# Seven products of half the tokens in the first feed-forward of a two-block kernel

## The chip, the core and the metric

The kernel runs on one core of one Trainium2 chip, in one launch. The metric is the device time in microseconds; lower is better. TensorE is written PE, its weight loads PEld, VectorE DVE, ScalarE ACT, GpSimd POOL, and SyncE, which issues the DMAs of the weights, SP.

## The reference, cut to what matters

256 tokens of width 1024, float32. Block one has two layers, each a mixer and a gated feed-forward; the change is in the feed-forward of layer 0. The scales, shifts and gates `sh`, `sc`, `g` are modulation vectors: products of one row `cs` with large matrices.

```python
def swiglu(h, w_gate, w_up, w_down):                     # 1024 -> 2816 -> 1024
    return (jax.nn.silu(h @ w_gate) * (h @ w_up)) @ w_down

for l in range(DEPTH):                                   # DEPTH = 2
    if l == N_A_LAYERS:                                  # keys and values ahead of layer 1
        kv_mod = cs @ kv_mod_w + kv_mod_b
        kv = shared_kv(x, kv_mod[:, :D], kv_mod[:, D:], kv_norm, w_kv)
    mod = cs @ mod_w[l] + mod_b[l]                       # six vectors a layer
    ...                                                  # mixer: recurrence (0), attention (1)
    h = modulate(rmsnorm(x, norm_ffn[l]), sh_f, sc_f)
    x = x + g_f[:, None, :] * swiglu(h, ffn_w_gate[l], ffn_w_up[l], ffn_w_down[l])
return rmsnorm(x, final_norm)
```

A second block (a recurrent mixer, pooling, attention, then 16 experts) follows and isn't touched.

## The kernel before

Everything is held transposed: a column is 128 features by 256 tokens. A weight is cut into tiles of 128 x 128; 16 tiles are one chunk of 1 MB, one DMA. All chunks lie in DRAM in the order of use. SP (`sync_program`, L2908 on) loads them in that order into six slots of a ring, and the refill of a slot waits until the chunk in it has been released: by PE (`freed`) when it starts the next chunk, or by DVE (`freed_v`) for a chunk of a modulation vector. The order on each engine is written out by hand, each engine's program in a function of its own, with semaphores between them.

**Modulation vectors.** `mod_vectors` (in `tensor_program` and in `vector_program`) makes a vector from four chunks. Each step takes one chunk: DVE multiplies two 128 x 1024 halves by a scalar and adds them to an accumulator. Two steps into the next vector PE sums the accumulator over partitions (`add_partitions`, eight products of one column) and one step later DVE adds the bias. Both engines call `steps(...)` at the same places, since the chunks lie in the one order of all weights. Eight vectors (32 steps) are made in the first feed-forward, one in the second.

**The plain feed-forward** (`ffn`, PE L784 on, DVE L2181 on). For each of 22 columns `f` PE makes gate and up with 8 products of 128 x 128 weights by 256 tokens each, and then takes one modulation step (`fill(f)`). ACT takes tanh of gate, DVE makes the column of `hid` with two operations, then does its own step. The two constant loads that ACT issues stand behind column 2, and the loads of the attention's bias rows behind column 15. Down has 8 columns of 22 products each; ten modulation steps lie behind its first six columns (`early_down`). DVE updates the residual column by column, scales it and adds up squares for the next norm.

**Seven products** (`seven_products`, `ffn_of_sevens`) are used in layer 1 before the change. Two columns by two input tiles by two halves of the tokens form a block; four tiles times 256 tokens (eight products of 128 tokens) become seven products of 128 tokens, of sums of weight tiles and of sums of token halves, accumulated in two banks. For that
- DVE makes four sums of each block's weight tiles, a chunk of four blocks at a time (`weight_sums`: 128 x 1024 and two of 128 x 512, in two buffers; the sums for chunk c + 2 are made once the products of chunk c are done);
- DVE makes sums of the token halves, once for h (`seven_h`) and once for each pair of `hid` (`half_sums`);
- ACT copies the first product out of its bank (`first_product`), and DVE puts the seven together (`join`: four operations) for each group, which is gate or up of two columns, or two columns of down.

Of a chunk PE first does the three products a block that need only raw weights, waits for `seven_w`, and does the other four. Groups take three pairs of banks in turn. Layer 1 does columns 0 and 1 plainly (column 0 works on the unnormalised h), ten pairs by sevens, six columns of down by sevens (`SEVEN_COLS`) and two plainly. Its one modulation vector has a step behind each of the first four pairs.

Of the kernel before, what the change touches and what calls it, by code (L numbers as in the profile page):

```python
# [114 lines left out]
SEVEN = (1,)  # L115
BLOCKS = 4
PLAIN = 2
PAIRS = (KF - PLAIN) // 2
SEVEN_COLS = 6
DOWN_BLOCKS = KF // 2  # L120
GROUP_BANKS = ((5, 4), (0, 1), (2, 3))
N_GROUPS = len(GROUP_BANKS)
# [4 lines left out]
PADS = 2 * (TPC // 2)  # L127

# [18 lines left out]
def hid_before(layer):  # L147

    return sum(PLAIN if i in SEVEN else KF for i in range(layer))


def res_before(norm):

    return sum(KD - SEVEN_COLS * (i in (2 * layer + 1 for layer in SEVEN)) for i in range(norm))


# [36 lines left out]
def early_down(n):  # L193

    return share(n, KD - 2, 8 * PER_VECTOR - KF) if n < KD - 2 else 0
# [396 lines left out]
def tensor_program(e, m, s, feed):  # L592
# [191 lines left out]
    def ffn(layer, norm_in, h_at, norm_out, fill, fill_down):  # L784
        for f in range(KF):
            for half, (name, sem) in enumerate((("gate", s.ffn_gate), ("up", s.ffn_up))):
                b = 2 * (f % 2) + half
                if f >= 2:
                    e.wait_ge(s.ffn_hid, KF * layer + f - 1)
                else:  # L790
                    e.wait_ge(s.xT, 8 * norm_in + 5 + b)
                if f == 0:
                    scaled_column(f"ffn_{name}{layer}", f, B[b], norm_in, None if half else NORMED[f"scaled_ffn{layer}"], sem)
                    continue
                out = B[b][:, 0:T]
                for k in range(KD):
                    if f == 1 and half == 0:
                        e.wait_ge(s.h, h_at + k + 1)
                    w = feed.tile(f"ffn_{name}{layer}", k, f)
                    if k < KD - 1:  # L800
                        fed(out, w, hT[:, k, :], k == 0, False)
                    else:
                        mm(out, w, hT[:, k, :], False, True).then_inc(sem, 1)
            fill(f)

        def free(n):
            if n < 2:
                e.wait_ge(s.ffn_hid, KF * layer + KF - 1)
            elif n < 4:
                e.wait_ge(s.ffn_hid, KF * layer + KF)  # L810
        residual(f"ffn_down{layer}", KF, lambda k: m.hid[:, k, :], norm_out, lambda k: e.wait_ge(s.ffn_hid, KF * layer + k + 1), free, fill_down)

    def seven_products(name, blocks, columns, part, sums, banks, first, last, before_block=lambda b: None):
# [7 lines left out]
        for run in runs:  # L821
            for i in run:
                b = blocks[i]
                before_block(b)
# [18 lines left out]
    def ffn_of_sevens(layer, norm_in, h_at, norm_out, fill):  # L843
        for f in range(PLAIN):
            for half, (name, sem) in enumerate((("gate", s.ffn_gate), ("up", s.ffn_up))):
                b = 2 * f + half
                e.wait_ge(s.xT, 8 * norm_in + 5 + b)
                if f == 0:
                    scaled_column(f"ffn_{name}{layer}", f, B[b], norm_in, None if half else NORMED[f"scaled_ffn{layer}"], sem)
                    continue  # L850
                for k in range(KD):
                    if half == 0:
                        e.wait_ge(s.h, h_at + k + 1)
# [5 lines left out]
        at = SEVEN.index(layer)  # L859
        groups = JOINED0 + at * (2 * PAIRS + SEVEN_COLS // 2)  # L860
        for p in range(PAIRS):
            for half, name in enumerate(("gate", "up")):
                g = 2 * p + half
                if g == 0:
                    e.wait_ge(s.seven_h, HALVES0 + at + 1)
                if g >= N_GROUPS:
                    e.wait_ge(s.joined, groups + g - N_GROUPS + 1)
                elif g:
                    e.wait_ge(s.ffn_hid, hid_before(layer) + g)
                seven_products(f"ffn_{name}{layer}", range(KD // 2), [PLAIN + 2 * p] * (KD // 2), lambda k, t: hT[:, k, t * P:(t + 1) * P],  # L870
                               m.h_sums, lambda n: GROUP_BANKS[g % N_GROUPS], lambda b: b == 0, lambda b: b == KD // 2 - 1)
            fill(p)
        todo = [(b, n) for n in range(0, SEVEN_COLS, 2) for b in range(DOWN_BLOCKS)]
        pair = [None]

        def banks(n):
            return GROUP_BANKS[(2 * PAIRS + n // 2) % N_GROUPS]

        def before_block(b):
            if b == 0:  # L880
                pair[0] = 0 if pair[0] is None else pair[0] + 1
                e.wait_ge(s.joined, groups + 2 * PAIRS - N_GROUPS + 1 + pair[0])
            if pair[0] == 0:
                e.wait_ge(s.seven_hid, HIDDEN0 + at * DOWN_BLOCKS + b + 1)
        for i in range(0, len(todo), BLOCKS):
# [2198 lines left out]
```

## Time and profile before

| | |
|---|---|
| median of 3 runs | 1649.24 us (1648.6 to 1650.08) |
| the profiled execution | 1648.98 us |
| its span, first to last instruction | 1647.1 us |
| busy PE / PEld / DVE / ACT / POOL | 1460.3 / 1135.2 / 700.7 / 277.8 / 69.3 us |
| first feed-forward | about 165 to 407 us of the span |
| second feed-forward | about 508 to 720 us |
| mean granted clock | 0.941, and 1.00 in both feed-forwards |

The page gives the busy time of each engine and, in tenths, how it lies over 40 equal slices of the span (41.2 us each). PE is busy nearly throughout, so its busy share doesn't show by itself who sets the pace: a timeline of the other engines in a stretch does. The last quarter of the span, the experts, is bound by the DMAs of weights.

### The profile page before, as it was taken

How to read it: one execution, taken by the hardware profiler on the slowest of the kernel's cores; microseconds unless marked ns; L12 is line 12 of the kernel's file. 1: busy time of each engine (PE TensorE's matmuls, PEld its weight loads, DVE VectorE, ACT ScalarE, POOL GpSimd, SP SyncE). 2: the span in 40 equal slices, each digit the busy share in tenths (PEclk: the TensorE clock that was granted, in tenths of full speed). 3: DMA queues.
4: the chain of work that ended last, by engine and by line, in shares of the span. 5: the costliest groups of instructions: out<-in, count | busy, mean ns of one | idle time of the engine just before them, and what ended most of it. 6: DMA issues, size and time to landing. Idle time of an engine off the chain costs nothing.

```text
span 1647.1 us, 27182 instructions
## 1 busy us (share of the span) xinstructions
PE 1460.3 (89%) x11854; PEld 1135.2 (69%) x11854; DVE 700.7 (43%) x1449; ACT 277.8 (17%) x668; POOL 69.3 (4%) x101
## 2 busy tenths in 40 slices
PE   6999999999999999999898899999987666667665
PEld 4888888888789999988777677887853222223222
DVE  3976544444346998556645742334211000000001
ACT  3142100000332000013423423220200000000001
POOL 0041000000000000000111103000000000000000
PEclk8999999999999999999999999999998778777777
DMA  9846777877334554443100002325999999999996
GB/s 388 341 148 244 308 307 276 337 284 278 140 110 160 213 222 164 170 154 128 53 27 27 27 27 77 128 104 221 390 367 420 421 419 420 420 421 420 419 420 286
DMA packets 57926, 407.09 MB, mean 247 GB/s; under 512 B 6216, under 2 KB 8520, under 8 KB 9168
## 3 DMA queue, kind: packets, MB, share of 16 engines
q1 hardware_dynamic: 52976, 383.01, 58.7%
q10 hardware_dynamic: 4832, 22.33, 3.4%
q8 instruction: 94, 1.54, 0.4%
q14 instruction: 24, 0.20, 0.0%
HBM read 404.26 MB, written 1.06 MB: 246 GB/s over the span
## 4 chain that ended last, share of the span: by engine, by line
PE 62%; DMA 23%; DVE 10%; ACT 2%; issue 1%; SPq 1%; POOL 1%; DVEq 0%; POOLq 0%
PE bank L597 61%; DMA arena<-weights 13%; DMA weight_ring<-weights 7%; DVE arena L1983 3%; DVE arena L1989 3%; DMA residual_T<-weights 2%; ACT arena L1534 1%; DVE arena L2150 1%; PE bank L604 1%; DVE arena L1986 1%; SPq L2920 1%; POOL arena L2823 1%; DVE ies_modulation_rows_rstd L2576 0%; DMA arena<-x 0%; ACT L1534 0%
## 5 line engine op out<-in xcount | busy, mean ns | idle before, releaser
L597 PE MATMUL bank<-normed_T,weight_ring 128*128 128x256 f32 (+1 forms) x2208 | 487.3, 369 | 5.4 <-ACT arena L1534 2.4
L597 PE MATMUL bank<-arena 64*64 64x64 f32 (+6 forms) x5182 | 415.7, 305 | 72.1 <-DMA arena<-weights 52.4
L597 PEld LDWEIGHTS bank<-normed_T,weight_ring 128*128 128x128 f32 x2208 | 395.6, 191 | 60.1 <-ACT arena L1534 5.3
L597 PEld LDWEIGHTS bank<-arena 64*64 64x64 f32 (+4 forms) x5182 | 307.5, 148 | 171.4 <-DMA arena<-weights 67.3
L597 PE MATMUL bank<-arena,weight_ring 128*128 128x256 f32 (+2 forms) x1662 | 345.9, 357 | 1.4 <-DVE arena L1989 0.9
L597 PEld LDWEIGHTS bank<-arena,weight_ring 128*128 128x128 f32 x1662 | 292.4, 190 | 35.2 <-DVE arena L1989 1.3
L1534 ACT ACTIVATE arena<-bank 128x256 f32<-128x256 f32 (+4 forms) x291 | 107.7, 372 | 980.9 <-PE bank L597 631.5
L1989 DVE SCALAR_TENSOR_TENSOR ies_modulation_rows_rstd<-ies_modulation_rows_rstd,bank 128x256 f32<-128x256 f32 x32 | 13.5, 421 | 276.7 <-ACT ies_modulation_rows_rstd L1534 150.6
L1989 DVE SCALAR_TENSOR_TENSOR arena<-weight_ring,silu_c,arena 128x1024 f32<-128x1024 f32 x77 | 98.9, 1284 | 2.4 <-DVE arena L1989 0.4
L1983 DVE TENSOR_TENSOR arena<-bank,arena 128x256 f32<-128x256 f32 (+2 forms) x173 | 63.6, 396 | 55.3 <-PE bank L597 42.9
L597 PE MATMUL bank<-weight_ring,arena 128*32 128x256 f32 (+1 forms) x576 | 58.4, 473 | 20.5 <-DMA weight_ring<-weights 20.5
L1534 ACT ACTIVATE arena<-arena 128x256 f32<-128x256 f32 (+4 forms) x125 | 57.5, 490 | 105.1 <-DVE arena L1983 63.4
L597 PE MATMUL bank<-arena,ies_modulation_rows_rstd 128*32 128x256 f32 x640 | 55.5, 494 | 20.4 <-DMA arena<-weights 15.8
L1989 DVE SCALAR_TENSOR_TENSOR arena<-arena,bank 128x256 f32<-128x256 f32 x65 | 27.4, 421 | 105.9 <-PE bank L597 76.4
L2823 POOL TENSOR_TENSOR arena<-arena 128x256 f32<-128x256 f32 (+5 forms) x71 | 57.1, 813 | 304.6 <-ACT arena L1534 165.2
L1983 DVE TENSOR_TENSOR arena<-arena 128x256 f32<-128x256 f32 (+3 forms) x143 | 59.0, 428 | 8.1 <-ACT arena L1534 3.9
L597 PEld LDWEIGHTS bank<-weight_ring,arena 128*32 128x32 f32 (+1 forms) x576 | 23.7, 132 | 52.5 <-DMA weight_ring<-weights 27.6
L597 PEld LDWEIGHTS bank<-arena,ies_modulation_rows_rstd 128*32 128x32 f32 x640 | 21.7, 134 | 50.9 <-DMA arena<-weights 28.3
L2793 DVE COPY ies_modulation_rows_rstd<-bank 128x256 f32<-128x256 f32 x16 | 6.8, 424 | 116.7 <-PE bank L597 116.7
L1989 DVE SCALAR_TENSOR_TENSOR arena<-arena 128x128 f32<-128x128 f32 (+3 forms) x118 | 53.4, 499 | 3.3 <-ACT arena L1534 1.9
L597 PE MATMUL bank<-weight_ring,ies_modulation_rows_rstd 128*32 128x256 f32 (+1 forms) x416 | 38.2, 507 | 15.3 <-DMA weight_ring<-weights 13.0
L1983 DVE TENSOR_TENSOR arena<-arena,bank 128x512 f32<-128x512 f32 (+1 forms) x44 | 28.9, 661 | 48.8 <-PE bank L597 48.5
(159 smaller groups left out, 802.3 us busy)
## 6 DMA issues: line engine op xcount, KB each, us to landing
weight_ring<-weights SPq DMA_DIRECT2D x239, 1024.0 KB, 6.7
arena<-weights SPq DMA_DIRECT2D x110, 1024.0 KB, 27.4
arena<-weights ACTq DMA_DIRECT2D x14, 1024.0 KB, 21.7
normed_T<-weights SPq DMA_DIRECT2D x7, 1024.0 KB, 27.8
residual_T<-weights SPq DMA_DIRECT2D x7, 1024.0 KB, 27.9
arena<-packed ACTq DMA_DIRECT2D x1, 2721.5 KB
arena<-bias_by_distance ACTq DMA_DIRECT2D x2, 1024.0 KB, 18.2
arena<-x SPq DMA_DIRECT2D x1, 1024.0 KB, 5.1
```

What stands on the lines that cost most here:

```text
L597: return e.matmul(out, lhsT, rhs, start=start, stop=stop, skip_group_check=True)
L604: return e.transpose(out, in_, ident[0:n, 0:n])
L1534: return e.activation(out, in_, f, **kw)
L1983: return e.tensor_tensor(out, a, b, op)
L1986: return e.tensor_scalar(out, a, s1, s2, op0, op1) if s2 is not None else e.tensor_scalar(out, a, s1, None, op0)
L1989: return e.scalar_tensor_tensor(out=out, in0=a, scalar=sc, in1=b, op0=op0, op1=op1)
L2150: e.reciprocal(m.rg[:, o], m.rg[:, o]).then_inc(s.gate_sig, 1)
L2793: e.tensor_copy(m.ye, B[3][:, 0:QW]).then_inc(s.e_y, 1)
L2823: return e.tensor_tensor(out, a, b, op)
L2920: e.dma_start(m.slots[slot], dram["weights"][c]).then_inc(s.filled[slot], 16)
```

## The change

Both layers now run one `ffn`, whose work is laid down by `plan`: two plain columns, then ten pairs. A unit is a plain column (gate and up) or one half (gate or up) of a pair: 22 units. `Counts` holds where each semaphore stands. Layer 0 takes a modulation step behind every unit (22), one behind each chunk of down but the first (8), and two behind column 6 of down. In layer 1 the vector's steps lie behind units 0, 2, 4, 6 and 8. The half chunk of padding ahead of the sevens moves from layer 1 to layer 0. The product for the bias rows goes to bank 6. The diff, cut to its core (the removed functions are those printed above):

```diff
-SEVEN = (1,)
+BANKS = ((0, 1), (2, 3), (5, 4))
+def plan(layer):
+    items = [(0, 1), (1, 1)]
+    while items[-1][0] + items[-1][1] < KF:
+        f = sum(items[-1])
+        items += [(f, 2)]
+    return items
...
+        self.units = [(i, half, f, n) for i, (f, n) in enumerate(self.items) for half in range(n)]
...
-def early_down(n):
-    return share(n, KD - 2, 8 * PER_VECTOR - KF) if n < KD - 2 else 0
+def early_down(c):
+    left = 8 * PER_VECTOR - len(COUNTS[0].units)
+    return 2 if c == DOWN_CHUNKS else share(c, DOWN_CHUNKS, left - 2)
+def last_steps(u):
+    return u % 2 == 0 and u < 2 * PER_VECTOR + 2
...
# tensor_program
+        def bank_free(u):
+            i, _, _, n = n_.units[u]
+            if n == 1:
+                e.wait_ge(s.ffn_hid, n_.hid + i + 1)
+            else:
+                e.wait_ge(s.joined, n_.joined + n_.group(u) + 1)
+        for u, (i, half, f, n) in enumerate(n_.units):
+            banks = BANKS[u % len(BANKS)]
+            if u >= len(BANKS):
+                bank_free(u - len(BANKS))
+            if n == 2:
+                if n_.group(u) == 0:
+                    e.wait_ge(s.seven_h, HALVES0 + layer + 1)
+                seven_products(f"ffn_{('gate', 'up')[half]}{layer}", range(KD // 2), [f] * (KD // 2), ...)
+                fill(u)
+                continue
...
+        for c in range(DOWN_CHUNKS):
+            some = todo[c * BLOCKS:(c + 1) * BLOCKS]
             seven_products(f"ffn_down{layer}", [b for b, _ in some], [n for _, n in some], ...)
+            fill_down(c)
...
+            if n == SEVEN_COLS:
+                fill_down(DOWN_CHUNKS)
...
+    feed.pad()
+    ffn(0, NORM_FFN0, ffn0_fill, lambda c: steps(early, early_down(c)))
...
     last = mod_vectors(10)
-    feed.pad()
-    ffn_of_sevens(1, NORM_FFN1, 4 * KD, NORM_FINAL, lambda p: steps(last, p <= PER_VECTOR))
+    ffn(1, NORM_FFN1, lambda u: steps(last, last_steps(u)), lambda c: None)
...
# vector_program
+        for u, (i, half, f, n) in enumerate(n_.units):
+            banks, g = BANKS[u % len(BANKS)], n_.group(u)
+            if n == 2:
+                e.wait_ge(s.seven_sum, n_.sums + g + 1)
+                sums_for_unit(u + 2)
+                if half:
+                    e.wait_ge(s.ffn_tanh, n_.hid + i + 1)
+                    link(stt(m.sig_, m.sig_, 1.0, m.joined[0], ALU.add, ALU.mult))
+                join(banks, half)
+                if half:
+                    stt(m.hid[:, f:f + 2, :], tiles(m.sig_, T), 0.5, tiles(m.joined[1], T), ALU.mult, ALU.mult).then_inc(s.ffn_hid, 1)
+                    e.wait_ge(s.ffn_hid, n_.hid + i + 1)
+                    hidden_sums(f // 2)
+                fill(u)
+                continue
...
                 while done[0] < len(ends) and ends[done[0]] <= stop:
                     e.wait_ge(s.seven_sum, ends[done[0]])
                     sums_for(done[0] + 2)
+                    fill_down(done[0] - n_.groups)
                     done[0] += 1
...
+    ffn(0, NORM_FFN0, NORM_KV, lambda u: steps(early, 1), keys_norm, lambda c: steps(early, early_down(c)))
...
+    ffn(1, NORM_FFN1, NORM_FINAL, weigh, lambda: shift_column(col("zero").to_broadcast([P, KD])))
```

## Rows read from the trace of the kernel before

**Rows 1.** Page of before: busy time, and tenths of 40 slices of the span.

```profile
PE 1460.3 (89%) x11854; PEld 1135.2 (69%) x11854; DVE 700.7 (43%) x1449; ACT 277.8 (17%) x668; POOL 69.3 (4%) x101
...
PE   6999999999999999999898899999987666667665
...
DVE  3976544444346998556645742334211000000001
```

**Rows 2.** Table by stretch: length, busy PE, PEld, DVE, ACT, POOL; clock; DMA.

```profile
178.95:324.00 145.05, 145.05 (x701) 127.55 (x700) 64.15 (x84) 8.13 (x21) 0.00 (x0) 1.00 0.82 322
522.40:647.40 125.00, 124.90 (x1116) 124.73 (x1117) 110.16 (x207) 10.28 (x28) 0.00 (x0) 1.00 0.54 200
```

**Rows 3.** Waits of DVE from 172 to 407: us in total, times, longest.

```profile
DVE arena L1989 <- PE bank L597: 53.9, 21, 2.6
DVE residual_T L1989 <- PE bank L597: 41.7, 8, 8.1
```

**Rows 4.** Timeline, first feed-forward: start, us, engine, line, tiles, shapes, count [idle].

```profile
206.79 0.42 DVE L1989 SCALAR_TENSOR_TENSOR arena<-arena,bank 128x256 f32<-128x256 f32 x1 [2.62 <-PE bank L597]
...
213.69 0.42 DVE L1989 SCALAR_TENSOR_TENSOR arena<-arena,bank 128x256 f32<-128x256 f32 x1 [2.62 <-PE bank L597]
...
213.49 1.84 PE L597 MATMUL bank<-packed_consts,arena 128*128 128x1 f32 x16
```

**Rows 5.** Timeline of PE, second feed-forward: first products of two units, one between.

```profile
528.85 0.61 PE L597 MATMUL bank<-normed_T,weight_ring 128*128 128x128 f32 x4
...
541.36 0.61 PE L597 MATMUL bank<-normed_T,weight_ring 128*128 128x128 f32 x4
```

**Rows 6.** Timeline of DVE, second feed-forward: one pair with a modulation chunk.

```profile
544.39 1.23 DVE L1983 TENSOR_TENSOR arena<-weight_ring 128x1024 f32<-128x1024 f32 x1 [0.24 <-DVE arena L1989]
...
546.99 1.53 DVE L1983 TENSOR_TENSOR arena<-bank,arena 128x256 f32<-128x256 f32 x4
548.61 1.23 DVE L1983 TENSOR_TENSOR arena<-weight_ring 128x1024 f32<-128x1024 f32 x1
...
555.24 2.60 DVE L1989 SCALAR_TENSOR_TENSOR arena<-weight_ring,silu_c,arena 128x1024 f32<-128x1024 f32 x2
558.08 1.23 DVE L1983 TENSOR_TENSOR arena<-weight_ring 128x1024 f32<-128x1024 f32 x1 [0.24 <-DVE arena L1989]
```

**Rows 7.** Timeline of DVE: the first operation of a modulation vector.

```profile
229.63 0.75 DVE L1986 TENSOR_SCALAR arena<-weight_ring,silu_c 128x1024 f32<-128x1024 f32 x1
```

**Rows 8.** Timeline of DVE: after the normalisation, first and second feed-forward.

```profile
171.64 0.15 DVE L2188 COPY arena<-bank 128x1 f32<-128x1 f32 x1
...
514.74 1.22 DVE L1983 TENSOR_TENSOR arena<-weight_ring 128x1024 f32<-128x1024 f32 x1
...
522.36 1.22 DVE L1983 TENSOR_TENSOR arena<-weight_ring 128x1024 f32<-128x1024 f32 x1
```

**Rows 9.** Timeline of DVE: residual updates of the last two columns of down.

```profile
397.43 0.48 DVE L1989 SCALAR_TENSOR_TENSOR residual_T<-bank,modulation,residual_T 128x256 f32<-128x256 f32 x1 [4.29 <-PE bank L597]
...
406.92 0.48 DVE L1989 SCALAR_TENSOR_TENSOR residual_T<-bank,modulation,residual_T 128x256 f32<-128x256 f32 x1 [8.11 <-PE bank L597]
```

**Rows 10.** DMA issues at 523, 219, 183, 190, 279: count, KB, median landing.

```profile
weight_ring<-weights SPq DMA_DIRECT2D x1, 1024.0 KB, 4.7
...
weight_ring<-weights SPq DMA_DIRECT2D x2, 1024.0 KB, 5.9
...
weight_ring<-weights SPq DMA_DIRECT2D x2, 1024.0 KB, 9.5
...
weight_ring<-weights SPq DMA_DIRECT2D x2, 1024.0 KB, 10.4
...
weight_ring<-weights SPq DMA_DIRECT2D x2, 1024.0 KB, 8.6
```

**Rows 11.** ACT's DMA queue, 180:215 and 270:310: packets, MB, share of engines.

```profile
q10 hardware_dynamic: 288, 2.92, 19.9%
...
q10 hardware_dynamic: 2080, 2.10, 15.1%
```

More of the change, by code:

```diff
@@ L127 @@
 PADS = 2 * (TPC // 2)
+def plan(layer):
[4 more added lines that the diff above has]
+    return items
+PLANS = [plan(0), plan(1)]
 def down_segments():
@@ L780, in tensor_program, with seven_products @@
                 mm(B[n - 4][:, 0:T], w, z, False, True).then_inc(s.res, 1)
[L784 to L813, printed above, removed]
+    def seven_products(name, blocks, columns, part, sums, banks, first, last, before_block=lambda b, n: None):
         w, slot, fill = feed.sevens_tiles(name, blocks, columns)
@@ new lines, in ffn @@
+        gates = 0
+        for u, (i, half, f, n) in enumerate(n_.units):
+            banks, g = BANKS[u % len(BANKS)], n_.group(u)
+            if n == 2:
+                first_product(g, n_.sums + g + 1, banks[0])
+            if n == 2 and half == 0:
+                e.wait_ge(s.ffn_hid, n_.hid + i)
+                e.wait_ge(s.joined, n_.joined + g + 1)
+                act(m.sig_, m.joined[0], ACT.Tanh, scale=0.5).then_inc(s.ffn_tanh, 1)
+            elif f == 0:
+                e.wait_ge(s.normed, NORMED[f"gate{layer}"] + 1)
+                act(m.sig[0], m.gate_in, ACT.Tanh, scale=0.5).then_inc(s.ffn_tanh, 1)
+            elif n == 1:
+                e.wait_ge(s.ffn_gate, n_.gate + sum(k == 1 for _, k in n_.items[:i]) + 1)
+                e.wait_ge(s.ffn_hid, n_.hid + i - (f == 1))
+                act(m.sig[f % 2], B[banks[0]][:, 0:T], ACT.Tanh, scale=0.5).then_inc(s.ffn_tanh, 1)
+            behind(u)
+            if (layer, u) == (0, 2):
@@ new lines, in ffn @@
+            sg, done = m.sig[f % 2], n_.gate + sum(k == 1 for _, k in n_.items[:i])
+            if u == 1:
+                sums_for_unit(3)
+            e.wait_ge(s.ffn_tanh, n_.hid + i + 1)
+            link(stt(sg, sg, 1.0, B[banks[0]][:, 0:T], ALU.add, ALU.mult))
+            e.wait_ge(s.ffn_up, done + 1)
+            link.wait()
+            stt(m.hid[:, f, :], sg, 0.5, B[banks[1]][:, 0:T], ALU.mult, ALU.mult).then_inc(s.ffn_hid, 1)
+            if u > 1:
+                sums_for_unit(u + 2)
@@ L2313, in ffn_of_sevens @@
+            if f % 2:
+                e.wait_ge(s.ffn_hid, n_.hid + i + 1)
+                hidden_sums(f // 2)
+            fill(u)
         next_norm()
-        done = [2 * PAIRS]
+        done = [n_.groups]
         def joined(n):
@@ L2318, in joined @@
                 return None
+            banks = BANKS[(len(n_.units) + n // 2) % len(BANKS)]
             if n % 2 == 0:
[L2320 to L2321 removed]
+                stop = n_.sums + n_.groups + PAIR_ENDS[n // 2]
+                while done[0] < len(ends) and ends[done[0]] <= stop:
                     e.wait_ge(s.seven_sum, ends[done[0]])
                     sums_for(done[0] + 2)
+                    fill_down(done[0] - n_.groups)
                     done[0] += 1
                 e.wait_ge(s.seven_sum, stop)
[L2326 removed]
+                join(banks, 0)
             return m.joined[0][:, n % 2 * T:(n % 2 + 1) * T]
[L2328 removed]
+        residual(m.mods(layer, 5), norm_out, joined=joined, behind=lambda n: fill_down(DOWN_CHUNKS) if n == SEVEN_COLS else None)
     early = mod_vectors(2, 3, 4, 5, 6, 7, 8, 9)
```

270 lines of the change are left out of this document (94 added, 176 removed).

## The prediction, made before the changed kernel ran

> **What bounds the kernel now.** I read the page first. TensorE (PE) is busy for 1460.3 us of 1647.1 at full granted clock through the first three quarters, and the line of tenths shows PE at 9 wherever the feed-forwards run, with VectorE (DVE) at 4 to 8 beside it [rows 1]. The table by stretch then splits the two feed-forwards: in the gate-and-up pairs of the first (178.95 to 324) PE is busy for all of it and DVE for 64.15 of 145.05 us; in the same work of the second, which already runs on seven products, PE is busy for 124.90 of 125.00 and DVE for 110.16 [rows 2]. So the first feed-forward is bound by PE, with DVE half idle, and the waits confirm it: DVE waits 54 + 42 us for PE between 172 and 407 [rows 3]. The second feed-forward is where to read what seven products cost, on both engines.
>
> **What PE saves.** Plain: DVE's closing operation of one column of hid comes at 206.79 and of the next at 213.69, so 16 tiles (8 of gate, 8 of up) take 6.90 us, 0.431 us a tile [rows 4]. Seven products: a unit (gate or up of two columns, 16 tiles, four blocks) begins with its raw products at 528.85, the next but one at 541.36, so 6.25 us each [rows 5]. A pair of columns falls from 13.80 to 12.50, ten pairs save 13.0. In down, 33 blocks at 4 x 0.431 = 1.73 become 6.25 / 4 = 1.56 each, 5.4 saved. PE's work is 18.4 us less in all. The 16 one-column products that sum up a modulation vector take 1.8 us [rows 4]; they stay, seven times in this stretch.
>
> **What DVE gains in work, and why it decides.** One pair of the second feed-forward, DVE without a gap [rows 6]. Gate unit: weight sums for a later unit 544.39 to 546.99 (2.60), join 1.62, together 4.22. Up unit: weight sums, (tanh+1)*gate, join, product, half sums of hid, 548.61 to 555.24, so 6.63. Then one modulation chunk (two 128x1024 multiply-adds and the release), 555.24 to 558.08, so 2.84. That pair with one chunk takes 13.69. The PE pair takes 12.50: DVE fell behind by 1.2 us a pair there, only for four pairs, and its lead of two units hid it.
>
> The first feed-forward has 32 modulation chunks, one per unit after the change (`fill(u)` behind both halves), so two per pair: 4.22 + 6.63 + 2 x 2.84 = 16.53 us per pair, against 12.50 + 0.9 (half a vector's partition sum) on PE, and against 13.80 + 0.9 before the change. **DVE becomes the bound**, and its pace is slower than the old PE pace. A vector's first chunk starts with a 0.75 operation instead of 1.29 [rows 7] and a vector ends with an 8-column addition (0.1), so two pairs cost 32.6 and ten pairs 163.0.
>
> Start. In the second feed-forward DVE goes from the end of the normalisation (514.74) to the start of the next weight sums (522.36) in 7.6 us: weight sums, column 0, sums of h [rows 8]. In the first the normalisation ends at 171.64 [rows 8], so sums of h end at 179.3 (PE, done with column 1 at 178.95, waits 0.4 there: it costs nothing once DVE is the bound). Then a chunk (2.3), weight sums (2.6), column 1 (0.95), half sums (1.15), a chunk (2.84): the first pair unit begins on DVE at 189.1. PE runs ahead up to here and first waits for weight sums around unit 6. Plus 163.0: 352.1. The old end of that work was 324.0.
>
> Down. From 352.1 DVE still has, ahead of the last weight sums: two small operations 0.4, six weight sums of 2.60 and one of 1.0 (a single block), five chunks of 2.84, two joins with their waits 3.4, four residual columns at 1.4: 39.8 after the saving of 0.4 of a vector's first chunk (here one in five chunks), so 391.9. Behind it PE has 0.9 of that block, two plain columns of 9.49 each (397.43 to 406.92 is one [rows 9]) and one partition sum of 1.8: 413.6. Those last two columns hide DVE's join, two residual columns and its last two chunks (5.7 us after column 6, under 9.49). Before, the last column's residual update came at 406.92 [rows 9] and PE's last product just ahead of it. **DVE's arithmetic alone: 413.6 - 406.9 = +6.7 us.**
>
> **The ring of weights.** Six slots are filled in order. A modulation chunk's slot is freed by DVE, and the next unit's weights are queued behind its refill on SP. One chunk alone lands in 4.7 us; of two issued together the median is 5.9 [rows 10], so the first lands at 4.7 and the second at about 7.3 after the first was issued. The unit's weights are wanted by DVE two units later, which is 7.06 us on when the unit between is gate (4.22 + 2.84) and 9.47 when it is up. So some 0.25 us a pair is lost, 2.2 over ten. In down the work between is a sum and a chunk, 5.44 us, under 7.3: a loss of 1.6 to 2.2 wherever no join lies between, twice. I take +6.4 for the ring; bounds 0 (the second lands like a first, no wait) and 10 (all four such places in down).
>
> **Two other loads cross it.** ACT starts 2.8 MB of constants behind unit 2 (the old column 2) and the 2 MB of bias rows behind unit 15. In the trace they take 19.9% of 35 us and 15.1% of 40 us of all 16 DMA engines, 7.0 and 6.0 us [rows 11], and landings of ring pairs beside them rise from 5.9 to 9.5 and 10.4 (issued at 183 and 190) and to 8.6 (at 279) [rows 10]. Before, PE did not notice, DVE had 50% idle. After, DVE wants each landing when it comes. Bounds 0 (hidden in the up units' spare 2.2 us) and 13 (all of both); two prolonged pairs of some 2.5 us each: I take +5. The Trainium skill (DMA: Bandwidth & Descriptors, "Queues, rings and completion order") says a DMA engine takes turns between its queues packet by packet, which the longer landings agree with; by that rule every byte of these loads goes ahead of ring bytes, and the sum would have 13 here and not 5.
>
> **Edits costed at nothing.** Second feed-forward: vector 10's chunks move from behind pairs 0 to 3 to behind units 0, 2, 4, 6, the last step to 8. DVE is then late by one chunk earlier; with the terms of [rows 6] carried through, weight sums for unit 10 end about 0.8 us before PE wants them. Cover: DVE's lead of two units; without it the chunk's 2.8. Bounds 0 to +2. The padding of half a chunk moves from ahead of the second feed-forward to ahead of the first, so chunks between (keys, attention) begin on tile 0 rather than 8: same bytes, same count, PE never waits for a load there; -1 to +1. ACT's first-product copies (0.28) and its tanh run inside DVE's weight sums as in the second feed-forward. The bias product moves from bank 4 to 6, no one waits. PE's wait for `mod_acc` comes three units after DVE's chunk: DVE is behind PE by two. Behind that wait are PE's raw products, needed later than DVE's own.
>
> **Sum.** 6.7 + 6.4 + 5 = 18.1 on the profiled execution's 1648.98 us (span 1647.1; median of the runs 1649.24): 1667.1. All later stages only shift: the feed-forward's end hands to keys and attention as before.
>
> **Rivals.**
> A. DVE's arithmetic alone, the ring keeps up: 1649.0 + 6.7 = 1655.7. For it: landings are medians, SP often has a slot free. Against: both chunks wait on one slot order.
> B, on the other side. PE keeps the pace: modulation chunks hide in DVE's lead and PE's 18.4 us come through: 1630.6. For it: in the second feed-forward PE ran on without a wait (124.90 of 125.00 [rows 2]) while DVE's pair took 13.69 against 12.50. It decides if DVE's pair stays under 12.50 + 0.9 plus what the lead covers over ten pairs; 16.53 against 13.4 makes 31 us of lag, and the lead is two units, 12.5 us at the very most. Only part of the lag hidden that way leads back to the forecast, since my start at 189.1 has the lead in it.
> C. Both loads and the ring at their upper bounds: 6.7 + 10 + 13 = 29.7, 1679.
> D. The chunks find cover that I don't see (the down stage gives back what gate and up lose), no change: 1649. Against: down holds DVE for 39.8 us beside 25 blocks of PE at 1.56, 39.0, so there is nothing to give back.
>
> **How the numbers follow.** Forecast with ring and loads 0.62; A 0.20; C 0.09; B 0.05; D 0.04. Range: from A's 1655 to 1676, which leaves out B, D and the end of C. What a measurement can tell from no change is about 0.2%, 3.3 us. Slower by more than that: forecast, A, C, 0.91; within: D, 0.04; faster: B, 0.05.
>
> **What would show it.** After the change: DVE at nine tenths or more from 190 to 395, pairs on DVE at 16.5 us or a little above, PE idle some 3 us a pair with weight sums (L1983) as the releaser; gate and up ending near 357, down near 425; DVE waiting for ring DMAs a few us in all, most of it beside the two loads of ACT and in down; the second feed-forward's 125.0 us unchanged. Wrong if a pair takes 13.4 or less, if a chunk costs DVE less than 2.6, or if PE waits for something other than weight sums.

## The result, and the profile after

| | before | after |
|---|---|---|
| median | 1648.92 us (1648.5 to 1650.08) | 1669.58 us (1667.92 to 1673.34) |
| the profiled execution | 1648.98 us | 1667.92 us |
| its span | 1647.1 us | 1666.1 us |
| first feed-forward, from the normalisation's reciprocal to that of the keys' norm | 166.68 to 409.16: 242.5 us | 165.52 to 428.40: 262.9 us |

The changed kernel is slower: 1.0127 times the time of before, 95% interval 1.0109 to 1.0145, or 20.7 us between the medians. 1667 was forecast, in 1655 to 1676. The third line of the table locates it: the stage with the change takes 20.4 us more. From its end to the reciprocal of the second feed-forward it is 100.6 us in both traces. So the gap between the spans, 19.0, is the 20.4, less 1.16 by which the stage happens to begin earlier and 0.2 behind it. (The stage begins between 165.5 and 168.9 in the kernels below, most of which are alike up to there; that is scatter. Behind it 100.6 us up to the second feed-forward hold in all of them. So "the stage", read from one profiled execution of each kernel, is the measure in what follows.)

Busy time of each engine, and tenths of 40 slices, on the page of after; it answers to [rows 1]:

```profile
PE 1449.4 (87%) x12532; PEld 1144.9 (69%) x12532; DVE 816.4 (49%) x1656; ACT 282.4 (17%) x681; POOL 69.3 (4%) x101
...
PE   6999898889999999999988999999987667667565
...
DVE  3976899888445988647747642424220000000001
```

PE's busy time is 10.9 us less (18.4 by the count of products; part of it went to a lower clock, last section) and the kernel takes longer. The tenths say where: in the five slices from 165 to 370 us PE falls from 9 to 8 in four, and DVE, which was at 4 and 5, stands at 8 and 9. Who waits for whom shows the same. The table by stretch of after (columns: time, busy PE, PEld, DVE, ACT, POOL, granted clock, share of the DMA engines, GB/s), for gate and up of the first feed-forward, for its down projection, and for the second feed-forward [rows 2]:

```profile
178.00:341.00 163.00, 140.48 (x1186) 136.78 (x1186) 143.59 (x233) 10.53 (x29) 0.00 (x0) 0.97 0.72 277
341.00:425.00 84.00, 76.67 (x594) 73.38 (x595) 71.60 (x105) 5.83 (x13) 0.00 (x0) 1.00 0.73 292
...
540.00:668.00 128.00, 127.73 (x1137) 127.20 (x1136) 112.65 (x211) 11.34 (x29) 0.00 (x0) 1.00 0.54 198
```

The first row has PE at 86% and DVE at 88%. Neither looks full, but DVE nearly is: of its 19.4 us without work 8.7 are waits for landings, and most of the rest are the short gaps between operations that depend on each other, which it has in every kernel. The waits of after between 172 and 430 us show who holds up whom (who waits, for what, us in total, times, longest):

```profile
PE bank L638 <- DMA weight_ring<-weights: 16.1, 10, 5.7
...
DVE arena L1987 <- DMA weight_ring<-weights: 15.5, 12, 3.8
...
PE bank L638 <- DVE arena L1987: 13.7, 11, 2.3
...
DVE residual_T L1993 <- PE bank L638: 3.2, 1, 3.2
```

Before, DVE waited 96 us for PE in this stage [rows 3]. Now it does so for any length once, 3.2 us at the last column, and PE waits for DVE's weight sums (L1987) or for the same chunk that DVE waits for. The order of the two engines has turned over. The ring has changed hands too: SP's refills wait 160.4 us for DVE's releases between 180 and 350 us and 1.1 for PE's, where before 121.4 us of such waits, between 180 and 320, were all for PE.

The timeline of DVE in after (start, duration, engine, line, operation, out<-in, count, idle time before it and its releaser): units of the first pairs, then the landings that came late, then down and the last column, which answers to [rows 9]:

```profile
187.80 1.23 DVE L1987 TENSOR_TENSOR arena<-weight_ring 128x1024 f32<-128x1024 f32 x1 [0.24 <-DVE arena L1993]
...
195.13 1.23 DVE L1987 TENSOR_TENSOR arena<-weight_ring 128x1024 f32<-128x1024 f32 x1 [0.51 <-DMA weight_ring<-weights]
...
208.20 1.23 DVE L1987 TENSOR_TENSOR arena<-weight_ring 128x1024 f32<-128x1024 f32 x1 [3.83 <-DMA weight_ring<-weights]
...
224.22 1.23 DVE L1987 TENSOR_TENSOR arena<-weight_ring 128x1024 f32<-128x1024 f32 x1 [0.24 <-DVE arena L1993]
...
228.44 2.61 DVE L1993 SCALAR_TENSOR_TENSOR arena<-weight_ring,silu_c,arena 128x1024 f32<-128x1024 f32 x2
231.37 1.23 DVE L1987 TENSOR_TENSOR arena<-weight_ring 128x1024 f32<-128x1024 f32 x1 [0.32 <-DMA weight_ring<-weights]
...
240.91 1.23 DVE L1987 TENSOR_TENSOR arena<-weight_ring 128x1024 f32<-128x1024 f32 x1 [0.24 <-DVE arena L1993]
...
310.60 1.23 DVE L1987 TENSOR_TENSOR arena<-weight_ring 128x1024 f32<-128x1024 f32 x1 [2.87 <-DMA weight_ring<-weights]
...
359.54 0.17 DVE L1993 SCALAR_TENSOR_TENSOR norm_gain<-modulation,packed_consts 128x8 f32<-128x8 f32 x1
...
364.33 1.23 DVE L1987 TENSOR_TENSOR arena<-weight_ring 128x1024 f32<-128x1024 f32 x1 [1.80 <-DMA weight_ring<-weights]
...
387.29 1.23 DVE L1987 TENSOR_TENSOR arena<-weight_ring 128x1024 f32<-128x1024 f32 x1 [2.56 <-DMA weight_ring<-weights]
...
403.65 0.16 DVE L1987 TENSOR_TENSOR modulation<-bank,packed_consts 128x8 f32<-128x8 f32 x1
...
426.17 0.48 DVE L1993 SCALAR_TENSOR_TENSOR residual_T<-bank,modulation,residual_T 128x256 f32<-128x256 f32 x1 [3.21 <-PE bank L638]
```

From 224.22 to 240.91 it is 16.69 us, one undisturbed pair: 16.53 of work and one wait for a chunk. An idle 0.24 ahead of weight sums is the gap behind the release of a modulation chunk, and is part of the 2.84; only what exceeds it is a wait. With that taken off (the wait at 364.33 has no chunk ahead of it and counts whole), twelve landings cost DVE 12.8 us in the stage: four beside ACT's two loads 6.7 (0.27 and 3.59 at the constants, 2.63 and 0.25 at the bias rows), six in other pairs 2.0, two in down 4.1.

In the chain of waits of after (start, duration, what held it), down is a row of such landings and weight sums, until PE takes over for the rest. The landing at 359.47 is the first of those then issued, 4.8 us, behind weight sums alone; the one at 380.28 is the second of two, 6.9 us, behind weight sums and a modulation chunk:

```profile
359.47 4.78 DMA weight_ring<-weights
...
380.28 6.94 DMA weight_ring<-weights
...
397.21 1.24 DVE arena L1987
...
399.95 63.39 PE bank L638 x298
```

### The profile page after: what moved, and what is told of

Its sections match the earlier page's. It is cut to its first block, busy times and chain, and to the rows that moved or that the text cites. A ratio compares the mean times of both kernels' runs of the same rounds, so it can differ in the third digit from the quotient of the medians.

```text
span 1666.1 us, 28803 instructions
## 1 busy us (share of the span) xinstructions
PE 1449.4 (87%) x12532; PEld 1144.9 (69%) x12532; DVE 816.4 (49%) x1656; ACT 282.4 (17%) x681; POOL 69.3 (4%) x101
## 4 chain that ended last, share of the span: by engine, by line
PE 45%; DMA 22%; DVE 8%; ACT 1%; SPq 1%; issue 1%; DVEq 0%
PE bank L638 45%; DMA arena<-weights 13%; DMA weight_ring<-weights 7%; DVE arena L1987 4%; DMA residual_T<-weights 2%; DVE arena L1993 1%; SPq L2907 1%; PE bank L645 1%; ACT arena L1555 1%; DVE arena L1990 0%; DVE ies_modulation_rows_rstd L2563 0%; ACT L1555 0%; DVE arena L2501 0%; DVE arena L2505 0%; DVE normed_T L1993 0%
## 5 line engine op out<-in xcount | busy, mean ns | idle before, releaser
L638 PE MATMUL bank<-arena 128*128 128x128 f32 (+7 forms) x5926 | 514.7, 300 | 90.7 <-DMA arena<-weights 57.4
L638 PEld LDWEIGHTS bank<-arena 128*128 128x128 f32 (+4 forms) x5926 | 398.1, 153 | 190.3 <-DMA arena<-weights 71.6
L638 PE MATMUL bank<-normed_T,weight_ring 128*128 128x256 f32 (+1 forms) x1888 | 400.1, 352 | 21.5 <-DMA weight_ring<-weights 16.5
L638 PEld LDWEIGHTS bank<-normed_T,weight_ring 128*128 128x128 f32 x1888 | 318.6, 193 | 61.9 <-issue 22.5
L1987 DVE TENSOR_TENSOR arena<-bank,arena 128x256 f32<-128x256 f32 (+2 forms) x265 | 97.3, 393 | 57.1 <-PE bank L638 42.9
L1555 ACT ACTIVATE arena<-arena 128x256 f32<-128x256 f32 (+3 forms) x135 | 63.8, 501 | 183.6 <-DVE arena L1987 141.5
L1987 DVE TENSOR_TENSOR arena<-weight_ring 128x1024 f32<-128x1024 f32 (+1 forms) x58 | 69.4, 1197 | 37.2 <-PE bank L638 17.9
L1987 DVE TENSOR_TENSOR arena<-weight_ring,arena 128x512 f32<-128x512 f32 (+1 forms) x116 | 78.8, 679 | 4.0
L638 PE MATMUL bank<-arena,ies_modulation_rows_rstd 128*32 128x256 f32 x640 | 57.0, 508 | 21.7 <-DMA arena<-weights 16.5
L1987 DVE TENSOR_TENSOR arena<-arena 128x128 f32<-128x128 f32 (+4 forms) x187 | 70.8, 396 | 9.3 <-ACT arena L1555 3.9
L638 PE MATMUL bank<-normed_T,arena 128*128 128x128 f32 (+1 forms) x402 | 69.6, 319 | 4.4 <-DMA normed_T<-weights 4.4
L1993 DVE SCALAR_TENSOR_TENSOR arena<-arena 128x128 f32<-128x128 f32 (+2 forms) x138 | 66.1, 519 | 3.6 <-ACT arena L1555 1.0
```

The source lines that it names most:

```text
L638: return e.matmul(out, lhsT, rhs, start=start, stop=stop, skip_group_check=True)
L1555: return e.activation(out, in_, f, **kw)
L1987: return e.tensor_tensor(out, a, b, op)
L1993: return e.scalar_tensor_tensor(out=out, in0=a, scalar=sc, in1=b, op0=op0, op1=op1)
```

## The experiments

The theory: DVE's arithmetic sets the pace of the stage; the landings of ring chunks that DVE has released late come on top, and ACT's two loads after that. Rivals: PE would keep the pace if the chunks were gone (so the ring is harmless); the number of pairs matters only through PE's saving. Stage times stand against before's 242.5 us; ratios to before with their 95% intervals.

| kernel | median us | ratio to before | stage, us |
|---|---|---|---|
| after | 1669.58 | 1.0127 (1.0109 to 1.0145) | +20.4 |
| no modulation arithmetic | 1644.51 | 0.9981 (0.9971 to 0.9991) | -4.8 |
| half of it | 1655.26 | 1.0034 (1.0022 to 1.0046) | +6.7 |
| gate and up plain, down by sevens | 1643.54 | 0.9967 (0.9957 to 0.9976) | -5.3 |
| chunk first | 1662.24 | 1.0078 (1.0057 to 1.0099) | +14.3 |
| loads moved | 1664.64 | 1.0092 (1.0074 to 1.0109) | +15.1 |
| both of these | 1660.32 | 1.0067 (1.0051 to 1.0082) | +8.7 |
| five pairs | 1642.38 | 0.9962 (0.9947 to 0.9977) | -6.0 |
| six pairs, chunk first, loads moved | 1637.15 | 0.9925 (0.9911 to 0.9938) | -11.1 |
| seven, the same | 1637.53 | 0.9928 (0.9910 to 0.9945) | -11.5 |
| eight, the same | 1643.25 | 0.9966 (0.9953 to 0.9978) | -6.1 |

**Modulation arithmetic cut away**, the loads and the order kept:

```diff
+                        n = 8 if 2 <= i <= 9 else D
-                        ins = stt(acc, w, m.silu_c[:, k:k + 1], acc, ALU.mult, ALU.add)
+                        ins = stt(acc[:, 0:n], w[:, 0:n], m.silu_c[:, k:k + 1], acc[:, 0:n], ALU.mult, ALU.add)
```

> The changed kernel, with seven of the eight multiply-adds of each modulation vector of the first feed-forward cut from 128x1024 to 128x8 (that part of the vectors is left out); all loads, slots, waits and PE's work stay. Theory (DVE's arithmetic is the bound, behind it the ring of weights): a chunk costs DVE some 0.65 us instead of 2.84, so its pair falls from 16.5 to 12.2. Then the ring bounds: from the release of one up unit's chunk, 7.3 us to the landing of the weights two units on, then 6.63 + 0.65 of work, is 14.6 a pair against 13.4 of PE; 1637 us in all, of which about 6 are the two loads of ACT. Rival 1 (arithmetic alone, the ring costs nothing by itself): 1628 to 1630. Rival 2 (it is the order of products, banks or joins, and not the chunks' arithmetic): no change from 1669.

1644.51 us, 25 less than after and 7.5 above what was expected. It is neither the 1669 of a kernel in which the chunks are innocent nor the 1630 of one in which their arithmetic is all. The timeline of DVE in this kernel, its wait beside the constants load, then the weight sums of up units, a pair apart, with the chunks that end the up units before two of them:

```profile
208.41 1.23 DVE L1987 TENSOR_TENSOR arena<-weight_ring 128x1024 f32<-128x1024 f32 x1 [7.75 <-DMA weight_ring<-weights]
...
243.01 1.23 DVE L1987 TENSOR_TENSOR arena<-weight_ring 128x1024 f32<-128x1024 f32 x1 [1.68 <-DMA weight_ring<-weights]
...
249.64 0.48 DVE L1993 SCALAR_TENSOR_TENSOR arena<-weight_ring,silu_c,arena 128x8 f32<-128x8 f32 x2
...
257.62 1.23 DVE L1987 TENSOR_TENSOR arena<-weight_ring 128x1024 f32<-128x1024 f32 x1 [2.53 <-DMA weight_ring<-weights]
...
272.52 1.23 DVE L1987 TENSOR_TENSOR arena<-weight_ring 128x1024 f32<-128x1024 f32 x1 [2.22 <-PE bank L638]
...
279.15 0.49 DVE L1993 SCALAR_TENSOR_TENSOR arena<-weight_ring,silu_c,arena 128x8 f32<-128x8 f32 x2
...
287.16 1.23 DVE L1987 TENSOR_TENSOR arena<-weight_ring 128x1024 f32<-128x1024 f32 x1 [2.56 <-DMA weight_ring<-weights]
```

Pairs take 14.61, 14.90 and 14.64 us, although DVE works 12.3 (4.22 + 6.63 and two cut chunks of 0.49 + 0.24) and PE needs 12.50 + 0.9. Those of 14.61 and 14.64 are the round of the ring: an up unit's chunk is released at 250.12 (249.64 + 0.48) and the up unit of the next pair starts at 257.62; released at 279.64, it starts at 287.16. So it is 7.5 us from release to landing, where 7.3 was assumed, then the up unit's 6.63 and its cut chunk: 14.6. The pair of 14.90 ends on PE's products (2.22 idle, released by PE) and says nothing on the ring. With a whole chunk's 2.6 in its place the round is 7.5 + 6.63 + 2.6 = 16.7 us, right beside the 16.5 of DVE's arithmetic.

The expectation allowed 6 us for ACT's two loads. DVE's waits beside them are 7.5 at the constants and 4.3 at the bias rows (0.4 and 3.9), 11.8 in all; that is most of the 7.5 by which it missed, and the rest stays open. DVE stands before the constants from 200.7 to 208.41 here, and from 204.4 to 208.20 in after: the landing comes at the same time, and who comes earlier waits longer.

**The second multiply-add of each chunk alone cut** (the same edit where `half` is 1):

> The changed kernel, with only the second multiply-add of each chunk of the first feed-forward cut to 128x8 (left out of the vectors). A chunk costs DVE some 1.7 us, its pair 14.25. Theory (arithmetic and ring): the ring's round, 7.3 + 6.63 + 1.7 = 15.6 a pair, is above both DVE's 14.25 and PE's 13.4; 1651. Rival 1 (arithmetic alone): 1630, since 14.25 against 13.4 is mostly hidden by the lead. Rival 2 (not the chunks): 1669.

1655.26, 4 above the forecast and far from 1630. DVE's weight sums of up units, two pairs in turn:

```profile
246.21 1.23 DVE L1987 TENSOR_TENSOR arena<-weight_ring 128x1024 f32<-128x1024 f32 x1 [1.89 <-DMA weight_ring<-weights]
...
261.79 1.23 DVE L1987 TENSOR_TENSOR arena<-weight_ring 128x1024 f32<-128x1024 f32 x1 [1.38 <-DMA weight_ring<-weights]
...
277.46 1.23 DVE L1987 TENSOR_TENSOR arena<-weight_ring 128x1024 f32<-128x1024 f32 x1 [1.93 <-DMA weight_ring<-weights]
```

These pairs take 15.58 and 15.67 us, each ended by a landing: the ring's round of 15.6 as expected, above DVE's 14.25 and PE's 13.4. So where DVE's own work is shorter the ring sets the pace. The 4 us by which the sum missed are not in the pairs' pace; here too DVE waits beside the loads (4.3 us at 209.39, 2.8 at 304.53), and how the rest divides wasn't followed up. From no arithmetic through half to all of it DVE's busy time in the stage goes from 169.1 to 194.5 to 228.2 us, and the stage by +11.5 and +13.7: over half of the added work is hidden in either step. A pair goes from 14.6 to 15.6 and then, with the ring and DVE's arithmetic level, to 16.5 or 16.7.

**Gate and up plain in layer 0**, down by sevens:

```diff
-        items += [(f, 2)]
+        items += [(f, 2)] if layer else [(f, 1), (f + 1, 1)]
```

> The changed kernel, nothing left out; layer 0 makes gate and up of all 22 columns plainly, and only six columns of down by sevens. Theory: DVE enters down without lag; PE's down is 5.4 shorter (33 blocks of 1.56 instead of 1.73), less 2 to 4 for the ring's round of 7.3 + 5.4 against two chunks' 12.5, so 1646 (1644 to 1648). Rival (down by sevens is slower by itself with ten modulation chunks beside it): 1651 or more.

1643.54, half a microsecond under the range. The waits between 172 and 430 us:

```profile
DVE arena L1993 <- PE bank L638: 45.3, 20, 2.6
...
DVE arena L1987 <- DMA weight_ring<-weights: 2.4, 1, 2.4
```

DVE waits for PE again at 20 of the columns, and the stage is 5.3 us shorter, all of the 5.4 that PE saves in down. So down's sevens pay in full where DVE comes to them on time, and the loss of the change comes with the ten pairs: they cost 5.3 + 20.4 = 25.7 us, where PE was to save 13.

**Each chunk ahead of its unit's join** (only the order on DVE, layer 0):

```diff
                 sums_for_unit(u + 2)
+                if layer == 0:
+                    fill(u)
...
-                fill(u)
+                if layer:
+                    fill(u)
```

> The changed kernel, nothing left out: in the first feed-forward's pairs DVE takes its modulation chunk right behind the weight sums and ahead of the join, so that the chunk's slot is released 1.6 us (gate) or 4.0 us (up) earlier; the same operations. Theory: DVE's arithmetic of 16.5 a pair stays the bound, the ring's round is hidden and half of what the two loads of ACT cost is too: 6 less than the change, 1660 to 1664. Rival (the ring's waits are no cost of their own, DVE would have waited for PE instead): 1669, no change. Other way: the join is later, and PE waits for banks: over 1669.

1662.24, as forecast: 6.1 us of the stage come back with the same work on every engine. The release, and with it the refill, goes out up to 4 us earlier. Waits between 172 and 430 us:

```profile
PE bank L638 <- DVE arena L1987: 21.2, 19, 2.0
...
DVE arena L1987 <- DMA weight_ring<-weights: 7.5, 5, 3.6
```

DVE's waits for landings fall from 15.5 to 7.5 (and 0.9 at a chunk), and PE's for weight sums rise from 13.7 to 21.2: what is left is mostly DVE's own pace.

**ACT's two loads moved out of the pairs**, the constants ahead of the stage (about 133 us), the bias rows behind column 6 of down:

```diff
+    e.dma_start(m.pk[:, EARLY_COLS:KEPT_COLS], dram["packed"][:, EARLY_COLS:KEPT_COLS]).then_inc(s.late, 16)
+    e.dma_start(m.passing, dram["packed"][:, KEPT_COLS:NCOLS]).then_inc(s.late, 16)
...
-            if (layer, u) == (0, 2):
...
-        squares(norm_out, SEVEN_COLS)
+        squares(norm_out, SEVEN_COLS, KD - 1)
+        if layer == 0:
+            bias_blocks()
+        squares(norm_out, KD - 1)
...
-        elif f == BIAS_AT + 3:
```

> The changed kernel, nothing left out; ACT's load of constants (2.8 MB) is issued ahead of the feed-forward, in the stretch from 133 us, and the bias rows (2 MB) behind column 6 of down, beside keys and values. Theory: these loads hold up ring weights that DVE wants at once; in the changed kernel's trace DVE waited 3.6 + 0.3 and 2.6 + 0.3 us beside them, so the first feed-forward gets 6.7 shorter: 20.4 over before becomes 13.7, 1662 to 1664. Rival (the ring alone makes DVE wait there, whoever else loads): DVE's waits stay, 1669. Rival 2 (the bias rows come too late for the attention where they now are): the gain is given back between 445 and 465 us.

1664.64, 0.6 above the forecast, and 5.3 us less than after in the stage, where 6.7 were expected: the other landings in the pairs now cost 3.2 us, for 2.0 in after. The two long waits are gone from the timeline of DVE; the one at 208.20 now reads

```profile
205.97 1.23 DVE L1990 TENSOR_TENSOR arena<-weight_ring 128x1024 f32<-128x1024 f32 x1 [0.24 <-DVE arena L1996]
```

Nothing is paid elsewhere: from the keys' reciprocal to that of the second feed-forward it is 100.6 us here too, so the rival by which attention would wait for its bias rows falls.

**Both edits together:**

> The kernel of e5_chunk_first (chunk ahead of the join), with the two loads of ACT moved as in e6; nothing left out. Theory: what is left is DVE's arithmetic, 163 us for ten pairs: the feed-forward is 8 to 9 us longer than before (242.5 from reciprocal to reciprocal) where the change is 20.4 longer, 1656 to 1658. If the sum of DVE's arithmetic is wrong, and the ring was all: 1649 or less.

1660.32 is 2.3 us above what I named for the time; the stage's +8.7 is within what I named for it. In the profiled execution the difference lies outside the stage: it begins 0.6 later than in before, and the second block takes 1.8 more. (For the same reason the medians of this kernel and of the one with the chunk first alone are only 1.9 us apart, within the spread of their runs, and it is the stages, 5.6 apart, that tell them apart.) Waits between 172 and 430 us, and then, from the timeline of DVE, weight sums of up units two pairs apart and the one large wait for a landing, in down:

```profile
PE bank L638 <- DVE arena L1990: 18.8, 17, 2.0
...
DVE arena L1990 <- DMA weight_ring<-weights: 3.2, 3, 2.5
```

```profile
212.81 1.23 DVE L1990 TENSOR_TENSOR arena<-weight_ring 128x1024 f32<-128x1024 f32 x1
...
245.07 1.23 DVE L1990 TENSOR_TENSOR arena<-weight_ring 128x1024 f32<-128x1024 f32 x1
...
377.10 1.23 DVE L1990 TENSOR_TENSOR arena<-weight_ring 128x1024 f32<-128x1024 f32 x1 [2.51 <-DMA weight_ring<-weights]
```

With next to no wait for a DMA left the stage is still 8.7 us longer than before. The term worked out as DVE's arithmetic alone, 6.7, and the 2.3 in down make 9.0. They fit a little too well: two pairs take 32.26 here (212.81 to 245.07) where 32.6 was worked out, as the gap of 0.24 ahead of weight sums is gone in this order, so ten pairs are some 1.7 shorter, and 1.4 lie elsewhere in the stage unexplained. DVE's pace is the bound all the same: between 197 and 377 us it waits for no landing, and PE waits for its weight sums. Order and transfers alone don't save ten pairs.

**Five pairs and five times two singles, in turn** (every other pair plain; order and loads as in after):

```diff
+        items += [(f, 2)] if layer or f % 4 == 2 else [(f, 1), (f + 1, 1)]
```

> The changed kernel, nothing left out: layer 0 takes five pairs by seven products and ten columns plainly, in turn; down as in the change. Theory: a pair and two plain columns cost DVE 16.5 + 8.0 = 24.5 and PE 13.4 + 14.7 = 28.1, so PE is the bound again and gives 1.3 us a pair, 6.5, and 5.4 in down less a few us of waits for the ring, and 1.2 from the earlier start: 1637 to 1643. Rival (each group by seven products costs more than it gives in this stage, whatever DVE's load): half of gate and up's loss stays, 1659.

1642.38, inside the range: two singles with their two chunks give DVE 7.6 us of work in PE's 14.7, and it catches up there. DVE still waits 18.5 us for landings, 8.2 of it at one, but with singles between most of that is slack: PE is busy for 159.3 of the 163 us from 178 to 341.

**Six pairs with both edits:**

```diff
+        items += [(f, 2)] if layer or (f - 2) // 2 in (1, 2, 4, 5, 7, 9) else [(f, 1), (f + 1, 1)]
```

> Six pairs by sevens and eight columns plainly in layer 0, taken in turn, the chunk ahead of the join, the two loads of ACT moved; nothing left out. Theory: six pairs and eight columns cost DVE 6 x 16.4 + 8 x 4.0 = 130 us and PE 6 x 13.4 + 8 x 7.35 = 139, so PE is the bound again, 7.8 shorter in gate and up and up to 5.4 in down, with few waits for the ring: 1636 to 1639. Rival (e4's five pairs were at an optimum set by DVE): 1642 or more.

1637.15, inside the range, 0.75% under before and 1.9% under after: of the kernels run the best, with seven level with it (next).

**Seven and eight pairs**, the same edit with pairs (0, 1, 3, 4, 6, 7, 9) and (0, 1, 2, 4, 5, 6, 8, 9):

> The mixed kernel with seven pairs (numbers 0, 1, 3, 4, 6, 7, 9 of ten) instead of six; chunk first and both loads moved as in the mixed kernel. Two columns with two chunks cost DVE 16.5 us as a pair and 7.6 us as two singles (two closings of 0.95, two chunks of 2.84), and PE 13.4 and 14.7. For the whole of gate and up that is DVE 139, PE 138 with seven pairs, against 130 and 139 with six. Theory (the slower of the two engines sets the time, the lead evens out the order): seven gives at most 1.3 us over six, and its ring waits may take that back, so 1635 to 1639, beside 1637.15 with six. Rival (every pair is worth its saving on PE, DVE's work is hidden as long as singles lie between): 1635.8 and the same step again with eight. Rival (DVE binds already at six): 8.9 us more, 1646.

> Eight pairs (numbers 0, 1, 2, 4, 5, 6, 8, 9), the rest as with seven. DVE 147.5 for gate and up, PE 136.6. Theory: past the crossing near seven each further pair costs DVE's difference, 16.5 - 7.6 = 8.9 us. From the kernel with all ten (1660.3) back by two pairs: 1642.5; from seven pairs (1637) on by one pair whose first part is still slack: 1645. So 1641 to 1645. Rival (every pair is worth its saving on PE): 1634.5. Rival (not the total but the number of pairs in a row decides, as three in a row outrun the lead of two units): both eight and seven lie well above, eight near 1650.

1637.53 and 1643.25. The table by stretch, 178 to 341 us, of six, seven and eight pairs and of ten with both edits (columns as above; one fence a kernel):

```profile
178.00:341.00 163.00, 163.00 (x1207) 155.20 (x1207) 143.53 (x231) 11.49 (x30) 0.00 (x0) 1.00 0.78 297
```

```profile
178.00:341.00 163.00, 162.72 (x1262) 156.07 (x1261) 149.86 (x242) 11.27 (x31) 0.00 (x0) 1.00 0.77 295
```

```profile
178.00:341.00 163.00, 157.45 (x1252) 151.21 (x1250) 151.27 (x245) 10.93 (x30) 0.00 (x0) 1.00 0.75 287
```

```profile
178.00:341.00 163.00, 145.10 (x1244) 140.49 (x1243) 152.96 (x243) 10.41 (x29) 0.00 (x0) 1.00 0.68 259
```

PE is full with six and seven, has 5.6 us of holes with eight and 17.9 with ten, while DVE stops rising at some 150 of 163 us; the rest are the short gaps between its dependent operations and its waits for landings. (The window holds the start of down too: gate and up end on DVE at 328.6, 329.8, 338.4 and 351.3 us.) The crossing worked out from rows of before, DVE 139 against PE 138 us with seven pairs, fits: PE is full with seven and not with eight. Past it a pair costs 5.4 us of the stage (seven to eight) and then 7.4 each (eight to ten: 14.8 in all), for DVE's difference of 8.9. Before it the last pair brings little: seven's stage is 0.4 shorter than six's, for PE's 1.3, and the ratios are level; what took the other 0.9 isn't separated. The rival by which each pair is worth its saving on PE (1634.5 with eight) falls. Whether three pairs in a row count for themselves isn't settled by these two: eight came where the totals put it, 1641 to 1645.

## Why the prediction was right, point by point

- **PE's saving** (18.4): where PE binds, the second feed-forward's 6.25 us a unit comes through in the main (5.3 of down's 5.4; with six pairs 5.4 + 7.8 = 13.2 worked out and 11.1 measured). In after none of it shows.
- **DVE's pair at 16.53, ten at 163.0**: right. The first pair unit starts at 187.80, where 189.1 less the 1.16 of the earlier start is 187.9. Gate and up end at 359.54, so 171.7 us, and less their 8.7 of waits for landings that is 163.0. "Near 357" was said, with a guess of the waits; 352.1 less 1.16 plus 8.7 is 359.6.
- **Down at 39.8 for DVE**: from 359.54 to 403.65, less 4.1 of waits, 40.0. PE's 21.7 behind it leads to 425.4, and the last residual update comes at 426.17. I said "near 425".
- **The ring, +6.4**: 2.0 in the pairs (2.2 forecast) and 4.1 in down (1.6 to 2.2 twice): 6.1. Part of this is luck. The second landing at 7.3 doesn't follow from the rows: a first of 4.7 and a median of 5.9 put it at 7.1, which would have left 0.04 a pair, 0.4 in all; 7.4 to 7.6 was measured. Single waits are 0.08 to 0.77, in six pairs. And of the two in down one was of another kind, a landing of 4.8 us behind weight sums alone.
- **The two loads, +5**: the term that was too small. The waits beside them are 6.7, and taking them out returned 5.3, since DVE then meets other landings sooner. The upper bound of 13 counted every byte of the loads as a delay of the ring. The Trainium skill (DMA: Bandwidth & Descriptors, "Queues, rings and completion order") says only that a DMA engine takes turns between its queues packet by packet, which the longer landings agree with (9.5 and 10.4 us beside the constants, for 5.9 [rows 10]). That all 13 reach DVE needs, besides, a ring whose bytes always wait and a DVE without slack; the DMA engines were busy for 0.72 of gate and up, and half of the 13 reached DVE. What became of the other half isn't separated.
- **The sum**: 6.7 + 12.8 of waits is 19.5, for a stage that grew by 20.4. 0.9 stays unexplained, most of it (0.8) behind the last weight sums. Forecast 18.1, so the stage is 2.3 over it, and the median, 1669.58, is 2.5 over 1667.1. That the profiled execution (1667.92) misses by 0.8 only is luck: its stage happened to begin 1.16 earlier.
- **The signs**: two of those named did not come. PE was to wait for weight sums alone; it waits 13.7 us for them and 16.1 for landings, which is what the prediction called a sign of being wrong. The landings are the ring chunks that DVE waits for at the same moments (208.20 and 310.60 on DVE, 208.25 and 310.65 on PE), so they are the priced terms seen from PE; that PE would show them too was overlooked. And DVE was to stand at nine tenths or more: it is busy for 88% of gate and up and 85% of down, since its own gaps and waits don't count as busy.
- **Edits costed at nothing**: the second feed-forward is unchanged with one step more for its vector (PE busy 127.73 of 128.00), and the move of the padding doesn't show.
- **The rivals**: A (the ring keeps up, +6.7) is not what after does, but what it comes near to, at +8.7, once the chunk goes first and the loads are moved. B (PE keeps the pace) fails by the pair's 16.5; with up to seven pairs among singles PE does keep it. D (no change) fails by the stage's 20.4. C (29.7) is 9 above it.
- **Half of the ten expectations on single runs missed**, by 7.5, 4, 2.3, 0.6 and 0.5 us. The 7.5 comes mostly of the two loads, taken at 6 us where DVE waited 11.8 beside them: they cost more the earlier DVE comes to them. The 2.3 lies outside the stage.

## What to carry to other kernels

A trade of one engine's work for another's has a break-even count that can be worked out before it is built: sum both engines over the whole stage for n groups and take the n where they cross (here near 7 of 10; six and seven measured level), and mix the two forms so that the lead is won back in between. Where the new bound engine also releases buffers of a ring, put the releasing work first in its unit, and keep other queues' large loads out of the stage: the same work took 0.6% less by that alone (ratios 1.0127 and 1.0067). A wait for a DMA is no fixed price either: an engine that comes sooner waits longer for the same landing (7.75 us against 3.83 here).

## What the runs showed of the hardware

**The granted clock fell within one idle stretch of PE.** In before it was 1.00 throughout this stage. In after PE waits for a landing at 310.65, and the timeline of PE shows the same group of four products going from 1.19 us to 0.61 (columns as for DVE); under it the table by stretch (columns as above):

```profile
310.65 1.19 PE L638 MATMUL bank<-normed_T,weight_ring 128*128 128x128 f32 x4 [5.66 <-DMA weight_ring<-weights]
...
312.06 1.06 PE L638 MATMUL bank<-normed_T,weight_ring 128*128 128x128 f32 x4
...
313.35 0.89 PE L638 MATMUL bank<-normed_T,weight_ring 128*128 128x128 f32 x4
...
314.30 0.61 PE L638 MATMUL bank<-normed_T,weight_ring 128*128 128x128 f32 x4
...
314.97 0.83 PE L638 MATMUL bank<-arena 128*128 128x128 f32 x6
```

```profile
300.00:305.00 5.00, 5.00 (x45) 4.81 (x43) 4.68 (x12) 0.28 (x1) 0.00 (x0) 1.00 1.04 355
305.00:310.00 5.00, 0.00 (x0) 0.00 (x0) 2.69 (x4) 0.00 (x0) 0.00 (x0) 0.71 0.98 361
310.00:315.00 5.00, 4.34 (x25) 4.38 (x26) 4.17 (x8) 0.18 (x1) 0.00 (x0) 0.61 0.93 387
```

The granted clock is 1.00, then 0.71 in the 5 us in which PE did nothing, then 0.61. These are mixes of its two levels, 2.4 and 1.2 GHz: in rows of one us each it is 0.50 from 308 to 313 and 1.00 again from 314. The first group takes twice what the fourth does. So this idle stretch cost PE more than its length, some 1.6 us more: three blocks of raw products take 3.65 (310.65 to 314.30), where the fourth takes 0.67 (314.30 to 314.97). After the 4.7 us without work ahead of 208.25 the first group takes 1.19 as well. In after DVE was the bound and waited for nothing of this; what it costs where PE is the bound no run here shows.

**The second of two chunks of 1 MB that one release lets go lands 7.4 to 7.6 us behind it** (in after and in the kernel without modulation arithmetic, from the end of DVE's releasing operation to the weight sums that wait for it), for 4.7 of one alone [rows 10]; with the DMA engines 0.72 busy in gate and up, it is this round that a late release exposes.
